# Denominators of the recurrent part gathered as rows of one PSUM tile and inverted once

## The diff under test

The spread of each pass carries 298 columns and no longer the bound. The denominators of all eight passes are gathered in one PSUM tile of 36 rows, one row for each head and direction, by products whose stationary operand is zero but for one column; they accumulate over all passes. After the last pass VectorE bounds and inverts that tile once, and eight small products spread the inverted rows over 128 partitions again, two to a bank, where VectorE multiplies them into the numerators. The numerators are copied out of PSUM by ScalarE in each pass. The scores of the own keys use one PSUM bank instead of two and come behind the read-out. GpSimd clears the stationary operands at the start of `mix`. The sums of squares come in other places of the attention units.

```
@@ -765,13 +765,13 @@
             for j in range(2):
-                act.activation(keep["rows"][:, 3 * OWN + j:3 * OWN + j + 1], tiny[:, 1:2], ACT.Exp, bias=tiny[:, 3:4]).then_inc(own_exp, 1)
+                act.activation(keep["rows"][:, 2 * OWN + j:2 * OWN + j + 1], tiny[:, 1:2], ACT.Exp, bias=tiny[:, 3:4]).then_inc(own_exp, 1)
             take_v(4)
...
             act.activation(keep["rows"][:, OWN:2 * OWN], nat[:, 1, 0:OWN], ACT.Exp, scale=-1.0, bias=tiny[:, 4:5]).then_inc(own_exp, 1)
-            act.activation(keep["rows"][:, 2 * OWN:3 * OWN], nat[:, 2, 0:OWN], ACT.Exp, scale=-1.0).then_inc(own_exp, 1)
+            act.activation(keep["rows"][:, 2 * OWN + 2:3 * OWN + 2], nat[:, 2, 0:OWN], ACT.Exp, scale=-1.0).then_inc(own_exp, 1)
             for t in range(5, TT - 1):
@@ -1076,10 +1076,12 @@
         mixed = keep["mix"]
-        NR = 3 * OWN + 2
+        NR = 2 * OWN + 2
         causal = sb("mx_causal", [P, 2, 2, OWN])
         state = sb("mx_state", [P, 2, MH, HD])
-        n_rep = [sb(f"mx_n_rep{j}", [P, P]) for j in range(2)]
+        one_at = sb("mx_one_at", [P, 2 * RW])
+        n_at = [sb(f"mx_n_at{j}", [P, 2 * RW]) for j in range(2)]
+        d_rows = sb("mx_d_rows", [RW, OWN])
         k_own = sb("mx_k_own", [P, MH, 2, P])
@@ -1118,6 +1120,11 @@
         nd_read = sem("mx_nd_read")
+        cols_set = sem("mx_cols_set")
+        d_done = sem("mx_d_done")
+        inv_out = sem("mx_inv_out")
+        inv_read = sem("mx_inv_read")
+        pool_link = sem("mx_pool_link")
         both = sem("mx_both")
@@ -1146,6 +1153,12 @@
+        def at_row(wide, n):
+            return wide[:, RW - 1 - row(n):2 * RW - 1 - row(n)]
+        d_bank = one[3][0:RW, 0:OWN]
         def bank(pair, n, width):
@@ -1181,7 +1194,11 @@
         def _(pool):
+            link = Links(pool, pool_link)
+            for wide in (one_at, *n_at):
+                op = pool.memset(wide[:, :], 0.0)
+            link.wait(op)
+            pool.memset(one_at[:, RW - 1:RW], 1.0).then_inc(cols_set, 1)
             for n in range(N):
@@ -1195,7 +1212,7 @@
                     pe.wait_ge(bc_read, n - 1)
-                pe.matmul(bank(0, n, NR), pick[:, n, :], rows[:, :], start=True, stop=True).then_inc(bc_done, 1)
+                pe.matmul(bank(0, n, NR), pick[:, n, :], rows[:, 0:NR], start=True, stop=True).then_inc(bc_done, 1)
@@ -1207,10 +1224,10 @@
-                if h >= 2:
-                    pe.wait_ge(pw_done, 2 * (h - 1))
+                if h:
+                    pe.wait_ge(pw_done, 2 * h)
                 for t in range(2):
-                    mm = pe.matmul(one[2 + h % 2][:, t * OWN:(t + 1) * OWN], k_own[:, h, t, :], q_ml[:, h, :], start=True, stop=True)
+                    mm = pe.matmul(one[2][:, t * OWN:(t + 1) * OWN], k_own[:, h, t, :], q_ml[:, h, :], start=True, stop=True)
                 mm.then_inc(s_done, 1)
@@ -1219,15 +1236,28 @@
                 pe.wait_ge(n_done, n + 1)
+                if n == 0:
+                    pe.wait_ge(cols_set, 1)
                 if n >= 2:
                     pe.wait_ge(nd_read, n - 1)
-                out = bank(1, n, 2 * OWN)
-                for part, (v, c) in enumerate((([v_ml[:, t, h, 0:MD] for t in range(2)], state[:, r, h, 0:MD]), ([ones[:, :]] * 2, n_rep[n % 2][:, :]))):
-                    o = out[:, part * OWN:(part + 1) * OWN]
-                    for t in range(2):
-                        pe.matmul(o, v[t], pw[n % 2][:, t, :], start=(t == 0), stop=False)
-                    mm = pe.matmul(o, c, qw[n % 2][:, :], start=False, stop=True)
-                mm.then_inc(nd_done, 1)
+                out = bank(1, n, OWN)
+                for t in range(2):
+                    pe.matmul(out, v_ml[:, t, h, 0:MD], pw[n % 2][:, t, :], start=(t == 0), stop=False)
+                pe.matmul(out, state[:, r, h, 0:MD], qw[n % 2][:, :], start=False, stop=True)
+                for t in range(2):
+                    pe.matmul(d_bank, at_row(one_at, n), pw[n % 2][:, t, :], start=(n == 0 and t == 0), stop=False)
+                pe.matmul(d_bank, at_row(n_at[n % 2], n), qw[n % 2][:, :], start=False, stop=(n == N - 1)).then_inc(nd_done, 1)
+            def invert_out(c):
+                if c == 0:
+                    pe.wait_ge(d_done, 1)
+                if c >= 2:
+                    pe.wait_ge(inv_read, c - 1)
+                for j in range(2):
+                    h = c // 2 * 2 + j
+                    mm = pe.matmul(one[2 + c % 2][:, j * OWN:(j + 1) * OWN], pick[:, 2 * h + c % 2, :], d_rows[:, :], start=True, stop=True)
+                mm.then_inc(inv_out, 1)
@@ -1265,7 +1295,7 @@
                 if n == 0:
-                    pe.wait_ge(pw_done, N)
+                    pe.wait_ge(inv_read, 4)
                 elif n == 1:
@@ -1285,28 +1315,32 @@
                     pe.wait_ge(turned_read, 2)
-                if n % 2 == 0:
-                    scores(n // 2)
+                    scores(0)
                 if n + 1 < N:
...
                     read_out(n - 1)
+                if n and n % 2 == 0:
+                    scores(n // 2)
             at_scores(1)
...
                     at_scores(n)
+                if n < 2:
+                    invert_out(2 * n)
+                    invert_out(2 * n + 1)
+                if n == 3:
+                    head_sums(0)
+                if 2 <= n <= UNITS + 1:
+                    at_turn(n - 2)
                 if n == 4:
                     head_sums(1)
-                if 2 <= n <= UNITS + 1:
-                    at_turn(n - 2)
                 if n >= 3:
                     at_values(n - 3)
-                if n == 3:
-                    head_sums(0)
         @block.scalar
@@ -1314,7 +1348,7 @@
                 if n >= 3:
-                    act.wait_ge(nd_read, n - 2)
+                    act.wait_ge(state_done, n - 2)
                 act.activation(bc[n % 3][:, :], bank(0, n, NR), ACT.Copy).then_inc(bc_read, 1)
@@ -1326,7 +1360,13 @@
                     act.wait_ge(nd_done, n - 1)
-                act.activation(n_rep[n % 2][:, :], ones[:, :], ACT.Identity, scale=state[:, n % 2, n // 2, MD:HD]).then_inc(n_done, 1)
+                if n == 0:
+                    act.wait_ge(cols_set, 1)
+                act.activation(n_at[n % 2][:, RW - 1:RW], state[:, n % 2, n // 2, MD:HD], ACT.Copy).then_inc(n_done, 1)
+            def take_num(n):
+                act.wait_ge(nd_done, n + 1)
+                act.activation(num[:, n % 2, n // 2, :], bank(1, n, OWN), ACT.Copy).then_inc(nd_read, 1)
@@ -1337,6 +1377,8 @@
                 spread_n(n)
+                if n:
+                    take_num(n - 1)
@@ -1363,9 +1405,11 @@
                     exps(n)
+                if n == 0:
+                    take_num(N - 1)
                 if n in PRE_TURNS:
                     w.late_act(act, [PRE_TURNS.index(n)])
-                if n == 1:
+                if n == 2:
                     act.wait_ge(both, 1)
@@ -1401,25 +1445,30 @@
                 c = state[:, r, h, :]
-                dve.scalar_tensor_tensor(out=c, in0=c, scalar=bc[n % 3][:, 3 * OWN:3 * OWN + 1], in1=one[n % 2][:, 0:HD],
+                dve.scalar_tensor_tensor(out=c, in0=c, scalar=bc[n % 3][:, 2 * OWN:2 * OWN + 1], in1=one[n % 2][:, 0:HD],
                                          op0=ALU.mult, op1=ALU.add).then_inc(state_done, 1)
...
                 dve.wait_ge(s_done, n // 2 + 1)
-                dve.tensor_tensor(pw[n % 2][:, :, :], dm[n % 2][:, :, :], one[2 + n // 2 % 2][:, 0:2 * OWN].rearrange("p (t n) -> p t n", t=2), ALU.mult)\
+                dve.tensor_tensor(pw[n % 2][:, :, :], dm[n % 2][:, :, :], one[2][:, 0:2 * OWN].rearrange("p (t n) -> p t n", t=2), ALU.mult)\
                    .then_inc(pw_done, 1)
-            def take(n):
-                h, r = n // 2, n % 2
-                dve.wait_ge(nd_done, n + 1)
-                out = bank(1, n, 2 * OWN)
-                d = den[:, r, h, :]
-                link.wait(dve.scalar_tensor_tensor(out=d, in0=out[:, OWN:], scalar=-1.0, in1=bc[n % 3][:, 2 * OWN:3 * OWN], op0=ALU.mult, op1=ALU.max))
-                link.wait(dve.tensor_tensor(d, d, out[:, OWN:], ALU.max))
-                link.wait(dve.reciprocal(d, d))
-                dve.tensor_tensor(num[:, r, h, :], out[:, 0:OWN], d, ALU.mult).then_inc(nd_read, 1)
+            def invert_rows():
+                dve.wait_ge(nd_done, N)
+                bound = rows[:, NR:NR + OWN]
+                link.wait(dve.scalar_tensor_tensor(out=d_rows[:, :], in0=d_bank, scalar=-1.0, in1=bound, op0=ALU.mult, op1=ALU.max))
+                link.wait(dve.tensor_tensor(d_rows[:, :], d_rows[:, :], d_bank, ALU.max))
+                dve.reciprocal(d_rows[:, :], d_rows[:, :]).then_inc(d_done, 1)
+            def divide(c):
+                dve.wait_ge(inv_out, c + 1)
+                if c == 0:
+                    dve.wait_ge(nd_read, N)
+                part = num[:, c % 2, c // 2 * 2:c // 2 * 2 + 2, :].rearrange("p h n -> p (h n)")
```

(15 more changed lines are left out.)

## The program it belongs to

```
def step(carry, xs):
    C0, n0, m0 = carry
    ...
    s = jnp.einsum('bhtd,bhsd->bhts', qc, kc) * jnp.exp(dmat - m[..., None])
    num = (jnp.einsum('bhts,bhse->bhte', s, vc)
           + w_inter[..., None] * jnp.einsum('bhtd,bhde->bhte', qc, C0))
    den = jnp.sum(s, axis=-1) + w_inter * jnp.einsum('bhtd,bhd->bht', qc, n0)
    h = num / jnp.maximum(jnp.abs(den), jnp.exp(-m))[..., None]
    ...
h_ml = h_f + rev(h_b)
o_ml = rmsnorm(h_ml, ml_g) * o_gate
```

## Where the time went without the edit

| | |
|---|---|
| time, median of 3 runs | 496.1 us (495.89 to 496.22) |
| profiled execution | 493.79 us |
| its span, slowest core / fastest core | 491.6 / 484.6 us |
| TensorE busy | 458.3 us (93%) |
| VectorE busy | 357.0 us (73%) |
| ScalarE busy | 241.9 us (49%) |
| GpSimd busy | 53.5 us (11%) |
| recurrent part, about 256 to 287.5 us: TensorE, VectorE, ScalarE, GpSimd busy | 30.91, 29.88, 9.65, 6.78 of 31.5 us |
| the first attention units, 287.5 to 300 us: TensorE, VectorE, ScalarE busy | 11.65, 9.12, 7.89 of 12.5 us |

### Profiler output for the unedited kernel

The page is one execution under the profiler, slowest core; times in us unless marked ns, Lnnn a source line. Parts: engine busy times, 40 slices in busy tenths (PEclk is TensorE's granted clock), DMA queues, the critical chain, the costliest instruction groups (busy, mean ns, idle before and its releaser), DMA issues. The chain is left out here.

```text
span 491.6 us, 7713 instructions; the slowest of 8 cores (484.6 to 491.6 us)
## 1 busy us (share of the span) xinstructions
PE 458.3 (93%) x2881; PEld 387.5 (79%) x2881; DVE 357.0 (73%) x639; ACT 241.9 (49%) x415; POOL 53.5 (11%) x48
## 2 busy tenths in 40 slices
PE   0878999999999999999999989969899999999997
PEld 0324588877888998888778767659899999999997
DVE  2439798685888974670059986973887999999862
ACT  2546271434004764251133257774577768687740
POOL 0005152000000101221063100000000011110000
PEclk9996999999999999999999999998989999999999
DMA  8987838604455893333090035748978696778701
GB/s 222 326 272 263 262 118 256 237 0 173 143 200 171 256 336 136 110 122 112 0 186 6 19 106 177 196 120 258 317 266 310 216 323 224 292 239 290 244 0 51
DMA packets 26565, 92.87 MB, mean 189 GB/s; under 512 B 3220, under 2 KB 4116, under 8 KB 26016
## 3 DMA queue, kind: packets, MB, share of 16 engines
q1 hardware_dynamic: 25648, 90.41, 56.6%
q10 hardware_dynamic: 720, 1.45, 1.2%
q0 software_dynamic: 160, 0.52, 0.3%
HBM read 90.41 MB, written 1.96 MB: 188 GB/s over the span
## 5 line engine op out<-in xcount | busy, mean ns | idle before, releaser
L313 PE MATMUL fi_acc<-fi_h,late_high_slices 128*128 128x296 f32 x192 | 51.3, 351 | 0.8 <-DVE fi_h L1771 0.8
L858 DVE SCALAR_TENSOR_TENSOR pj_mod_acc<-raw_slices,keep_csilu,pj_mod_acc 128x512 f32<-128x512 f32 x56 | 42.1, 751 | 11.9 <-DMA raw_slices<-in_stream 6.2
L310 PE MATMUL fi_acc<-fi_h,late_low_slices 128*128 128x148 f32 x192 | 44.1, 238 | 0.0
L275 DVE TENSOR_TENSOR low_slices<-raw_slices,high_slices 128x512 fp32r<-128x512 f32 x53 | 34.4, 697 | 7.7 <-ACT high_slices L269 7.4
L269 ACT ACTIVATE high_slices<-raw_slices 128x512 fp32r<-128x512 f32 x58 | 34.6, 628 | 8.6 <-PE pj_unit L313 4.0
L313 PEld LDWEIGHTS fi_acc<-fi_h,late_high_slices 128*128 128x128 f32 x192 | 37.1, 193 | 0.8 <-DVE fi_h L1771 0.8
L310 PEld LDWEIGHTS fi_acc<-fi_h,late_low_slices 128*128 128x128 f32 x192 | 37.3, 197 | 0.0
L304 DVE TENSOR_TENSOR late_low_slices<-raw_slices,late_high_slices 128x1024 fp32r<-128x1024 f32 x25 | 30.2, 1221 | 8.7 <-ACT late_high_slices L297 8.2
L313 PE MATMUL fi_acc<-fi_g,late_high_slices 128*128 128x296 f32 x120 | 30.3, 341 | 0.0
L1579 POOL TENSOR_TENSOR fi_g<-fi_gx,fi_g 128x296 fp32r<-128x296 f32 x11 | 11.4, 1036 | 173.0 <-ACT fi_g L1708 173.0
L297 ACT ACTIVATE late_high_slices<-raw_slices 128x1024 fp32r<-128x1024 f32 x25 | 26.0, 1051 | 8.5 <-DMA raw_slices<-in_stream 6.7
(11 more groups left out here) (314 smaller groups left out, 1298.3 us busy)
## 6 DMA issues: line engine op xcount, KB each, us to landing
raw_slices<-in_stream SPq DMA_DIRECT2D x116, 512.0 KB, 6.2
more_raw_slices<-in_stream SPq DMA_DIRECT2D x35, 512.0 KB, 7.1
tokens<-in_xT SPq DMA_DIRECT2D x4, 1024.0 KB, 12.7
mx_bias<-in_bias SPq DMA_DIRECT2D x16, 192.0 KB
fi_x<-in_x_own SPq DMA_DIRECT2D x1, 592.0 KB, 5.3
mx_state<-in_start SPq DMA_DIRECT2D x1, 516.0 KB, 5.3
out_new_state<-mx_state SPq DMA_DIRECT2D x1, 516.0 KB
out_new_v<-values SPq DMA_DIRECT2D x1, 512.0 KB
```

Source lines behind the costliest of these rows:

```text
L275: return eng.tensor_tensor(lo, self.raw_at(PLACE["w", i]), hi.bitcast(F32), ALU.subtract)
L310: low = lambda: pe.matmul(out[:, 0:n], a[1], b[:, 0, :], start=False, stop=False)
L313: mm = pe.matmul(out, a[0], b, start=first, stop=last)
L858: dve.scalar_tensor_tensor(out=to, in0=raw, scalar=csilu[:, k:k + 1], in1=to, op0=ALU.mult, op1=ALU.add).then_inc(w.mod_used, 1)
```

## Measured

The kernel now needs 1.4% more time.

| | before | after |
|---|---|---|
| time, median of 4 runs each, same chip | 496.16 us | 502.95 us |
| ratio, 95% interval | | 1.0144 (1.0108 to 1.0180) |
| profiled execution | 493.79 us | 502.23 us |
| `mix`, from its first transposition to the first of `finish`, mean of 8 cores | 84.81 us | 91.91 us |
| in it: recurrent part, to the start of the last read-out product (its second instruction) | 39.06 | 39.87 |

The account below looks back on a forecast made before the run. TensorE was taken to set the pace, VectorE merely keeping step. Passes -2.2, handover +3.3 and clearing +0.4 summed to +1.5 us: 497.6 us, range 495.0 to 499.8, slower at 0.58.

Parts of the forecast that it names:

- Step 1: Recurrent part: TensorE sets the pace at 4.21 us per pass without scores; taking about 2 us off VectorE is worth little.
- The strongest way to the other side: Passes held by VectorE after all shrink by 0.6 us each, 4.8 us in all, giving about 494.6 us; faster had 0.2.
- Step 2: Recurrent part: a narrower spread saves TensorE 0.27 to 0.32 us per pass, 2.2 us over seven or eight passes.
- the claim that the read-out keeps six products, and its time: In each pass, the read-out stays at six products of 148 moving columns, taking 1.61 us.
- the clearing on GpSimd: Clearing on GpSimd delays the first key weighting by an estimated 0.4 us.
- Step 3: Handover from last read-out to scores: 4.1 us put ahead, 0.8 us of waiting removed, plus 3.3 us.
- a chain of 1.9 us: After the last read-out, TensorE stands behind bound, maximum and reciprocal for about 1.9 us.
- eight products of 2.2 us: In the handover after the chain, eight products of 0.27 us each take 2.2 us.
- an old wait of 0.8 us: Before the change, TensorE idled only 0.8 us between last read-out and scores; this waiting is removed.
- The units did not catch up: Attention units, after the handover: bound by TensorE, so its 3.3 us isn't caught up.

## Looking back

### Why the prediction was wrong: the handover was mis-sized, and the passes gave nothing

Forecast was 497.6 us (495.0 to 499.8), slower by 1.5 us, with the chance of slower at 0.58. Measured were 502.95 us, slower by 6.8 us by the medians and by 1.44% (1.08% to 1.80%) in the ratio of the runs. The direction and the place were right; two terms of the sum, the saving in the passes and the handover, were off, and one, the clock, was missing.

**The main cause.** The single inversion for all passes stands between the recurrent part and the attention units, and TensorE's instructions are so ordered that it has nothing to do meanwhile: it stood 1.84 us for the inverted rows. From the last read-out product to the first product with attention values the kernel took 4.64 us before and 11.32 us after, mean of 8 cores: 6.7 of the 7.1 us by which the stage grew, and still 6.1 us when a sum of squares that was only moved across this boundary is left out. With the same instructions ordered so that scores and a transposition run during the inversion, this stretch took 7.09 us, and the whole kernel was 0.70% slower than the kernel before (0.41% to 1.00%), not 1.44%.

**Step 1, right: TensorE sets the pace of the passes.** VectorE lost eight rounds of bounding, inverting and multiplying and stood 12.0 us before its weightings, where it had stood 0.5 us, and no pass became shorter by that. The strongest way to the other side, passes held by VectorE that shrink by 0.6 us each, is ruled out by it.

**Step 2, wrong: the passes get 2.2 us shorter.** The spread did shrink as forecast, from 0.95 to 0.70 us. But the claim that the read-out keeps six products, and its time, failed: its denominator products have 36 stationary columns instead of 128, and it grew from 1.61 to 1.83 us, with another 0.1 us in the update behind it. The number of moving columns was the same; the change of the shape, 128 to 36 and back, costs TensorE about 0.1 us each time. The recurrent part grew by 0.8 us, of which 0.4 us are the clearing on GpSimd, sized rightly (TensorE stood 0.40 us for it ahead of the first update). With stationary operands of 128 columns, zero but for one, the read-out took 1.62 us and the recurrent part fell from 39.9 to 38.0 us on the cores whose clock stayed up, although the longer clearing cost 0.47 us more. So the changes of width cost 2.3 us in all and ate the 2.0 us that eight spreads saved at 0.25 us each: -2.0, +2.3 and +0.4 come within 0.1 us of the 0.8 measured. The Trainium skill, TensorEngine Tiling (Array Packing), section Key Properties, says that changing the tiling mode drains TensorE. The 0.1 us at each change of width agrees with such a drain; the trace doesn't show the mode itself.

**Step 3, wrong in size: the handover costs 3.3 us.** It cost 6.1 us, counted from the last read-out to the first product with values of the second attention unit, where every kernel has done the same work: 9.02 us before, 15.16 after. The forecast took a chain of 1.9 us and eight products of 2.2 us, less an old wait of 0.8 us. The chain itself was sized well: from the end of the last read-out to the third score it took 4.4 us on a core whose clock was still up (285.7 to 290.05 us), against 4.1 us forecast. What the runs make of the 6.1 us:

- 2.5 us are the eight products that spread the inverted rows (forecast 2.2); they stay when everything else is taken away.
- 1.85 us are TensorE's stand behind bound, maximum and reciprocal (forecast 1.9). With the stand filled by useless products this way took 13.74 us, with scores and a transposition in their place 11.89 us.
- 1.4 us are the clock, which the sum did not hold at all: 15.16 us with the stand empty, 13.74 us with it filled.
- 0.4 us remain. The forecast took 0.8 us of old waiting away, but other waits took its place: apart from the stand TensorE is idle for 1.67 us of this way at full clock, and was for 1.43 us in the kernel before. The last 0.1 to 0.2 us were not taken apart.

**The missing term: the clock.** After the stand TensorE's granted clock fell from 1.0 to 0.5, that is from 2.4 to 1.2 GHz, on all eight cores, for 3.4 or 6.8 us, while the engine worked without a pause; the scores took 1.99 us instead of 1.05. With seven useless products in the stand and nothing else changed, it fell there on no core, and the handover was 1.4 us shorter. A stand of 2.47 us in the kernel before, brought about by one moved wait, made it fall on five of eight cores, and a fall cost 1.6 us. The Trainium skill, TensorE: Matmul & The Clock Gate, section "What's actually happening", says that a hardware monitor sets the gate by how busy TensorE has been recently; the traces agree, as the clock fell on eight of eight cores behind the empty stand and on none behind the filled one. The fall came 0.7 us after work was taken up again on one core and 3.3 us after it on another.

**The units did not catch up**, as forecast: behind the second unit's first product with values, the rest of `mix` took 36.75 us before and 36.89 us after.

**Open.** With scores and a transposition put in front of the spreading products, and stationary operands of 128 columns as well, the stage was 2.6 us longer than before, near the 2.1 us expected, but the whole kernel 0.89% slower (0.50% to 1.27%); what the slowest core loses beyond the stage was not found. The share of the clock in the whole time is not shown, only its share in the stage. Why the clock fell on every core behind 1.84 us of standing and on only five behind 2.47 us was not taken apart.

### What to carry to other kernels

Gathering small work of many passes into one piece at the end turns hidden work into a serial link: ask which engine waits for it, and give that engine independent instructions to put in between, before looking at how much busy time is saved. Relieving an engine that merely kept step was worth nothing here. If the piece makes TensorE stand for about 2 us, price its clock too, and if a product is made narrower in its stationary operand among wide ones, look at the starts of its neighbours.

### What the runs showed of the hardware

- Products of 148 moving columns in fp32 start 0.25 us apart among 128-column operands, but 0.34 us lie between the last with 128 stationary columns and the first with 36, and 0.35 us at the way back. Fewer stationary columns made the sequence longer. Fewer rows seem to cost alike: the spread, 36 rows by 128 columns among products of 128 by 128, takes 0.70 us from start to start for its 298 moving columns, where an estimate from 0.25 us for 148 gives 0.50, and the first pair of products behind it takes 0.60 us and not 0.50.
- A stand of TensorE of 1.84 us was followed by a granted clock of 0.5 on 24 of 24 cores of three executions (the kernel after twice, and with 128 stationary columns), one of 2.47 us, in another kernel, on 5 of 8, one of 0.8 us on none of 8. The fall comes late: on one core TensorE took up work at 287.5 us and the clock fell at 290.8 us.
- The reciprocal takes 1.07 us for 36 partitions by 148 elements and 1.08 us for 128 partitions by 148.
